# Second layer's mixer: one fp32r matmul per broadcast row, sums of the weights on GpSimd, and a new order of the heads' steps

## The chip, the cores and the metric

The kernel runs on one core of a Trainium2 chip. The metric is the device time of one execution in microseconds, and less is better. The core has a tensor engine (PE, with its weight loads PEld), a vector engine (DVE), a scalar engine (ACT), GpSimd (POOL) and a queue that only starts transfers (SP).

## The reference, cut to what matters

The program is a stack of blocks over 512 tokens of width 1024. The change touches one of them, the mixer of the second layer. It has two halves that share one input projection: a gated linear recurrence (LRU) and an mLSTM with 4 heads of width 128. Their outputs are projected by `w_mix_out` and added to the residual.

```python
b = jnp.cumsum(log_f, axis=-1)
log_d = jnp.where(incl, b[..., :, None] - b[..., None, :] + i_pre[..., None, :], -jnp.inf)
m_loc = jnp.max(log_d, axis=-1)
w_loc = jnp.exp(log_d - m_loc[..., None]) * jnp.einsum('bhnld,bhnsd->bhnls', q, k)
num_loc = jnp.einsum('bhnls,bhnsd->bhnld', w_loc, v)
den_loc = jnp.sum(w_loc, axis=-1)
...
h = num / jnp.maximum(jnp.abs(den), jnp.exp(-m_t))[..., None]
h = h * lax.rsqrt(jnp.mean(h * h, axis=-1, keepdims=True) + NORM_EPS)
return jax.nn.sigmoid(o_pre) * h.reshape(B, T, MLSTM_WIDTH) * norm_g
```

The kernel does not cut the 512 tokens into chunks. It computes the causal weights of a head for all pairs of tokens, so each query needs the sum of its weights over all keys (the denominator), the weighted sum of the values (the numerator), and two numbers of its own: the running maximum M and the number F that gives exp(-m).

## The kernel before

**Projections.** Activations lie transposed, 128 features on the partitions and 512 tokens along the row. Each float32 operand of a large projection is split into two fp32r parts, hi and lo, and a tile of the product is three fp32r matmuls (`mm3`) for each 128 rows of the contraction. ACT makes the hi part of a weight unit (`whi`), DVE the lo part (`wlo`, 128x2048 elements), into two buffers each. Projection tiles go to two of the eight PSUM banks (`of_dense`), everything else in this stage to the other six (`of`), in turn.

**The stage `mix1`.** Each engine has its own program. Inside it, several Python generators (`project`, `lru`, `values`, `gates`, one `head` for each of four heads, on ACT also `convolved`) are merged by `together`: in each round every generator runs to its next `yield`. I call such a round a step; step 0 is the first. `pause(n)` lets n steps go by. So the order of instructions on each engine is written by hand through the numbers given to `head(...)`, and an engine executes it strictly in that order, waiting on semaphores where an input isn't there.

**Steps of PE's `project`.** Steps 0 to 3: tiles x0 to x3 (LRU input). Step 4: the input and forget gates ("if", 4 rows each). Steps 5 to 8: m0 to m3 (mLSTM input). Steps 9 to 12: g0 to g3 (LRU gate, through Gelu). Steps 13 to 16: o0 to o3 (output gate, through Sigmoid). Steps 17 to 24: the eight tiles of the LRU half of the output projection, "lru_out". After all steps come eight tiles "out" for the mLSTM half. Beside them lie, in `head(hd, start, rows, score, value, sums)`: q and k at step `start`, M at `rows`, four blocks of scores at `score`, F with denominator and numerator at `value`, and the sum of squares for the norm at `sums`. On DVE the numbers are `head(hd, conv, dist, weigh, total, out)`, on ACT `head(hd, keys, decay, total, root, out)`.

**One head.** `dist` (DVE, four `ts` instructions) makes M minus the key's number for each block of 128 keys against the later queries: blocks of 512, 384, 256 and 128 columns, 1280 in all, side by side in `pts`. ACT takes the exponential. `weigh` (DVE) multiplies the diagonal part by the causal mask `mca` and the block by the scores in PSUM, block order 0, 1, 3, 2. Denominator and numerator are then float32 matmuls over the four blocks: with `ones` as the weights for the denominator, with `vT` for the numerator. ACT copies or squares the results (step `total`), DVE forms the squares to be summed (`sq`, step `total`), PE sums them over the partitions (`sum`), ACT makes the root, and DVE scales and splits the result (`yb`).

**M and F.** The rows of M and F for the four heads lie on partitions 0 to 3 of `m1` and `fv`. To bring a row to all partitions, PE multiplies it with a 4x128 matrix `hsel` that has ones in the row of the head. This is a float32 matmul with 4 contraction rows and 512 columns, eight of them in the stage.

**What waits for what around the change.** On DVE, `gates` at steps 4 to 6 makes M and F with two scans. At steps 6 to 9 DVE runs the four mLSTM convolutions (`conv4`, four instructions of 128x512 each), which need the copies of m0 to m3 by ACT. ACT's step 8 and 9 hold the LRU's eight exponentials and four Tanh, the split of a weight unit, three Silu, copies of the values and four square roots; at step 10 come the Gelu of g0 and g1, which give their PSUM banks back. GpSimd only starts four loads at the head of the stage, and adds squares for the next norm at its end (`Carry`).

Of the kernel before, what the change touches and what calls it, by code (L numbers as in the profile page):

```python
# [11 lines left out]
P = 128  # L12
T = 512
# [59 lines left out]
def constants():  # L73

    c = {}
    f = np.float32
    half = 128
    inv = (f(10000.0) ** (-np.arange(half, dtype=f) / f(half))).astype(f)
    ang = (np.arange(T, dtype=f)[None, :] * inv[:, None]).astype(f)
    c["cosq"], c["sinq"] = np.cos(ang), np.sin(ang)  # L80
    s = np.arange(P)[:, None].astype(np.float64)
    t = np.arange(T)[None, :].astype(np.float64)
    lgs = [np.log(1.0 - 2.0 ** (-5.0 - h)) for h in range(4)]
    c["dec"] = np.concatenate([np.where(t >= s, np.exp(lg * np.maximum(t - s, 0)), 0.0) / 16.0 for lg in lgs], axis=1)
    inv = (f(10000.0) ** (-np.arange(16, dtype=f) / f(16))).astype(f)
    ang = (np.arange(T, dtype=f)[None, :] * inv[:, None]).astype(f)
    rt, rd = np.zeros((P, T)), np.zeros((P, P))
    rt[:64] = 1.0
    rt[64:80], rt[80:96] = np.cos(ang), np.cos(ang)
    rt[96:112], rt[112:128] = -np.sin(ang), np.sin(ang)  # L90
    for i in range(64, 96):
        rd[i, i] = rd[i, i + 32] = rd[i + 32, i] = rd[i + 32, i + 32] = 1.0
    c["rtab"], c["rdup"] = rt, rd
    a, b = np.arange(P)[:, None], np.arange(P)[None, :]
    same64 = a // 64 == b // 64
    c["m64i"] = same64 & (a <= b)
    ac, bc = np.arange(P)[:, None] % 64, np.arange(64)[None, :]
    c["c16"] = (ac // 16 == bc // 16) & (bc < ac)
    c["c16t"] = (ac // 16 == bc // 16) & (ac < bc)
    c["coff"] = (ac // 16 != bc // 16) & (bc < ac)  # L100
    c["c64s"] = ac < bc
    c["c64i"] = ac <= bc
    c["cid"] = ac == bc
    c["mcau"] = a <= b
    c["bones"] = same64
    c["seg"] = np.broadcast_to((np.arange(T) % 64 != 0)[None, :], (P, T))
    hs = np.zeros((P, 4, P))
    for h in range(4):
        hs[h, h, :] = 1.0
    c["hsel"] = hs.reshape(P, 512)  # L110
    return np.concatenate([np.asarray(c[n], dtype=np.float32) for n, _ in CONSTS], axis=1)
# [288 lines left out]
def build(nc, D, phases):  # L400
    ctx = ExitStack()
    with ctx:
# [2147 lines left out]
        def mix1(ends, prev, nxt):  # L2550
# [8 lines left out]
            qw, qw_src, l_qw = mat("qkv")  # L2559
            hsel, hsel_src, l_hs = con("hsel", "lru")  # L2560
# [5 lines left out]
            iv, fv, m1 = (al(T) for _ in range(3))  # L2566
# [24 lines left out]
            off = [0, 512, 896, 1152]  # L2591

# [9 lines left out]
            def tensor(pe):  # L2602
# [42 lines left out]
                def head(hd, start, rows, score, value, sums):  # L2645
# [3 lines left out]
                    def maxima():  # L2649
                        b = ps.take("M", hd, of=of)  # L2650
                        pe.wait_ge(S.V.of("gates"), l_hs.of("x"), ps.empty("M", hd))
                        pe.mm(b, hsel[0:4, hd * P:(hd + 1) * P], m1[0:4, :]).then_inc(*up(S.P, "M", hd))
# [17 lines left out]
                    pe.mm(b, hsel[0:4, hd * P:(hd + 1) * P], fv[0:4, :]).then_inc(*up(S.P, "F", hd))  # L2670
                    for name, lh in (("den", ones), ("num", None)):
                        b = ps.take(name, hd, of=of)
                        pe.wait_ge(S.V.of("pts", hd), S.A.of("v", 3), ps.empty(name, hd))
                        for j in range(4):
                            nt = T - j * P
                            w = vT[:, j * 512 + hd * P:j * 512 + (hd + 1) * P] if lh is None else lh
                            i_ = pe.mm(b[:, j * P:T], w, pts[:, off[j]:off[j] + nt], j == 0, j == 3)
                        i_.then_inc(*up(S.P, name, hd))
# [5 lines left out]
                together(project(), lru(), values(), gates(), head(0, 10, 10, 11, 13, 15), head(1, 11, 11, 12, 15, 17),  # L2684
                         head(2, 12, 12, 13, 16, 18), head(3, 17, 18, 19, 21, 24))
# [3 lines left out]
            def vector(dve):  # L2689
# [63 lines left out]
                def gates():  # L2753
                    i_g, f_g, a, c, o, m = (x[0:4, :] for x in (iv, fv, t1, t2, one, m1))
                    yield from pause(4)
                    for dst, r, b in ((fv, 32, "b_f"), (iv, 0, "b_i")):
# [16 lines left out]
                    yield  # L2773
                    dve.wait_ge(S.P.of("uT"))
                    dve.cp(uT, ps.ap("uT")[:, 0:16]).then_inc(*up(S.V, "uT", frees=("uT",)))

                def head(hd, conv, dist, weigh, total, out):
# [12 lines left out]
                    for bank, js in enumerate(scores):  # L2790
                        for j, c in js:
# [6 lines left out]
                                *up(S.V, "pts", hd, frees=("s", hd, bank)))  # L2798
                    yield from pause(total - weigh)
# [14 lines left out]
                together(project(), gates(), lru(), head(0, 6, 10, 11, 14, 16), head(1, 7, 11, 12, 16, 18),  # L2814
                         head(2, 8, 12, 13, 17, 19), head(3, 9, 18, 19, 22, 25))
# [3 lines left out]
            def scalar(act):  # L2819
# [88 lines left out]
                def gates():  # L2908
# [6 lines left out]
                    act.act(a, a, ACT.Ln, bias=1.0).then_inc(*up(S.A, "log1p"))  # L2915

                def convolved():
                    yield from pause(9)
                    for hd in range(4):
# [3 lines left out]
                        if hd > 1:  # L2923
                            yield

                def head(hd, keys, decay, total, root, out):
# [9 lines left out]
                    for j in range(4):  # L2936
# [20 lines left out]
                together(project(), convolved(), values(), lru(), gates(), head(0, 10, 10, 13, 15, 16), head(1, 11, 11, 15, 17, 18),  # L2957
                         head(2, 12, 12, 16, 18, 19), head(3, 17, 18, 21, 24, 25))
# [3 lines left out]
            def gpsimd(pool):  # L2962
# [4 lines left out]
                pool.dma(mca, mca_src).then_inc(*l_mc.up("x", by=16))  # L2967
                carry.gpsimd(pool)
# [1101 lines left out]
```

## Time and profile before

| | |
|---|---|
| time, median of 3 runs | 3104.7 us (3102.66 to 3105.78) |
| profiled execution, its own time | 3100.67 us |
| its span in the trace | 3098.9 us |
| PE busy | 2997.8 us (97%), 17696 instructions |
| DVE busy | 1741.0 us (56%) |
| ACT busy | 1272.6 us (41%) |
| POOL busy | 318.4 us (10%) |
| chain that ended last | PE 87%, DVE 6%, ACT 5%, issue 2% |

The stage `mix1` lies between about 1040 and 1243 us of the span. The busy time of PE is modelled from the starts of its matmuls, and neighbouring matmuls overlap in the records; the distance from one start to the next is the better measure of what one costs. One float32 matmul of the program appears as two instructions in the trace, one fp32r matmul as one.

### The profile page before, as it was taken

The numbers are of one execution on the slowest core, as the hardware profiler recorded it, in microseconds if no ns is written. First come the engines' busy times: TensorE is split into PE (matmuls) and PEld (weight loads), VectorE is DVE, ScalarE is ACT, GpSimd is POOL, SyncE is SP. The second block draws the span as 40 slices with busy tenths as digits, with TensorE's granted clock in tenths as the row PEclk, the third lists the DMA queues.
The fourth block names the chain that finished last, engine by engine and source line by source line (L and its number), as shares of the span: only waits on it lengthen the run. The fifth ranks groups of instructions, "written<-read, shape, count | busy, mean of one in ns | idle before, by whom it ended". The sixth has DMA issues, their size and how long they took to land.

```text
span 3098.9 us, 41482 instructions
## 1 busy us (share of the span) xinstructions
PE 2997.8 (97%) x17696; PEld 2469.0 (80%) x17696; DVE 1741.0 (56%) x2154; ACT 1272.6 (41%) x1702; POOL 318.4 (10%) x285
## 2 busy tenths in 40 slices
PE   8988889999999999999999998999999999999999
PEld 5877678778888766778888775689998888878998
DVE  6444454547544775546544745676666453566665
ACT  5443333434322564433322545544444333344443
POOL 1010000100000100000000200124310000013240
PEclk9999999999999999999999999999999999999999
DMA  5341023223332311323332331233332222233331
GB/s 186 113 112 29 29 72 127 96 68 96 95 91 90 111 61 55 109 68 95 95 88 92 92 90 28 55 96 99 105 110 92 85 86 98 69 89 102 100 107 67
DMA packets 340104, 274.89 MB, mean 89 GB/s; under 512 B 28768, under 2 KB 308832, under 8 KB 339408
## 3 DMA queue, kind: packets, MB, share of 16 engines
q1 hardware_dynamic: 335552, 252.83, 27.3%
q0 software_dynamic: 4368, 19.41, 1.9%
q8 instruction: 139, 2.28, 0.3%
q14 instruction: 45, 0.37, 0.0%
HBM read 263.83 MB, written 8.39 MB: 88 GB/s over the span
## 4 chain that ended last, share of the span: by engine, by line
PE 87%; DVE 6%; ACT 5%; issue 2%; POOL 0%; DMA 0%; DVEq 0%; SPq 0%; ACTq 0%; POOLq 0%
PE ps L189 86%; ACT arena L203 2%; ACT whi L206 1%; DVE arena L212 1%; DVE arena L220 1%; DVE wlo L212 1%; PE ps L192 1%; DVE hT L212 1%; DVE xlo L220 0%; ACT L203 0%; POOL arena L212 0%; DVE sml L229 0%; ACT arena L206 0%; DVE split L212 0%; DMA arena<-in_x 0%
## 5 line engine op out<-in xcount | busy, mean ns | idle before, releaser
L189 PE MATMUL ps<-split,whi 128*128 128x512 f32 (+1 forms) x3008 | 888.2, 373 | 14.6 <-DVE hT L212 6.0
L212 DVE TENSOR_TENSOR wlo<-wraw,whi 128x2048 fp32r<-128x2048 f32 (+5 forms) x261 | 565.8, 2170 | 485.1 <-ACT whi L206 484.5
L189 PE MATMUL ps<-xhi,whi 128*128 128x512 f32 (+2 forms) x2040 | 765.4, 380 | 17.4 <-DVE xlo L212 7.1
L189 PE MATMUL ps<-xhi,wlo 128*128 128x512 f32 (+2 forms) x1984 | 741.9, 374 | 0.0
L189 PE MATMUL ps<-xlo,whi 128*128 128x512 f32 (+2 forms) x1944 | 730.1, 376 | 0.0
L189 PEld LDWEIGHTS ps<-split,whi 128*128 128x128 f32 x3008 | 548.8, 189 | 131.2 <-issue 25.0
L206 ACT ACTIVATE whi<-wraw 128x2048 fp32r<-128x2048 f32 (+5 forms) x261 | 457.0, 1754 | 337.6 <-PE ps L189 237.2
L189 PE MATMUL ps<-split,wlo 128*128 128x512 f32 (+1 forms) x1504 | 553.6, 368 | 0.0
L189 PEld LDWEIGHTS ps<-xhi,whi 128*128 128x128 f32 (+1 forms) x2040 | 381.8, 189 | 101.1 <-issue 14.4
L189 PEld LDWEIGHTS ps<-xhi,wlo 128*128 128x128 f32 (+1 forms) x1984 | 374.5, 189 | 69.1 <-issue 5.1
L189 PEld LDWEIGHTS ps<-xlo,whi 128*128 128x128 f32 (+1 forms) x1944 | 365.8, 188 | 68.4
L206 ACT ACTIVATE arena<-ps 128x512 f32<-128x512 f32 (+2 forms) x372 | 185.4, 507 | 453.6 <-PE ps L189 368.0
L189 PEld LDWEIGHTS ps<-split,wlo 128*128 128x128 f32 x1504 | 284.1, 189 | 48.2 <-issue 4.6
L189 PE MATMUL ps<-arena 64*64 64x64 f32 (+8 forms) x4118 | 297.0, 261 | 24.3 <-ACT arena L203 9.3
L212 DVE TENSOR_TENSOR hT<-hT,ps 128x512 f32<-128x512 f32 x264 | 181.1, 686 | 229.0 <-PE ps L189 218.6
L212 POOL TENSOR_TENSOR arena<-arena 128x512 f32<-128x512 f32 x78 | 106.7, 1371 | 1832.7 <-ACT arena L203 1831.8
L189 PEld LDWEIGHTS ps<-arena 64*64 64x64 f32 (+4 forms) x4118 | 212.2, 145 | 99.4 <-issue 52.4
L212 DVE TENSOR_TENSOR arena<-arena,ps 128x256 f32<-128x256 f32 (+4 forms) x256 | 132.2, 527 | 256.3 <-PE ps L189 196.5
L206 ACT ACTIVATE split<-arena 128x512 fp32r<-128x512 f32 (+4 forms) x200 | 153.1, 769 | 218.5 <-DVE arena L212 209.7
L203 ACT ACTIVATE arena<-arena 128x512 f32<-128x512 f32 (+4 forms) x188 | 114.8, 623 | 230.7 <-DVE arena L220 137.2
L212 DVE TENSOR_TENSOR split<-arena,split 128x512 fp32r<-128x512 f32 (+4 forms) x200 | 171.6, 874 | 64.1 <-ACT split L206 61.9
L212 DVE TENSOR_TENSOR arena<-arena 128x512 f32<-128x512 f32 (+3 forms) x200 | 135.4, 687 | 42.4 <-ACT arena L203 20.2
(132 smaller groups left out, 2430.6 us busy)
## 6 DMA issues: line engine op xcount, KB each, us to landing
wraw<-in_ffn_w_up SPq DMA_DIRECT2D x128, 512.0 KB, 5.2
wraw<-in_odd_w_in SPq DMA_DIRECT2D x24, 1024.0 KB, 5.1
wraw<-in_ffn_w_gate SPq DMA_DIRECT2D x44, 512.0 KB, 3.9
wraw<-in_ffn_w_down SPq DMA_DIRECT2D x20, 1024.0 KB, 5.2
wraw<-in_ffn_w_down SPq DMA_DIRECT2D x24, 768.0 KB, 4.4
wraw<-in_xattn_wkv SPq DMA_DIRECT2D x16, 1024.0 KB, 5.7
wraw<-in_xattn_wq SPq DMA_DIRECT2D x8, 1024.0 KB, 5.1
wraw<-in_xattn_wo SPq DMA_DIRECT2D x8, 1024.0 KB, 5.2
```

What stands on the lines that cost most here:

```text
L189: return self.e.matmul(out, lhsT, rhs, start=start, stop=stop, skip_group_check=True)
L192: return self.e.transpose(out, in_, ident)
L203: return self.e.activation(out, in_, f, bias=bias, scale=scale, accum_out=acc)
L206: return self.e.activation(out, in_, ACT.Copy, scale=scale)
L212: return self.e.tensor_tensor(out, a, b, op)
L220: return self.e.scalar_tensor_tensor(out=out, in0=a, scalar=s, in1=b, op0=op0, op1=op1)
```

## The change

All of it is in `mix1` and in the constant `hsel`.

- **Rows M and F.** `hsel` gets ones also on partitions 32 to 35. ACT copies it once as fp32r (`pick`, 128x512). DVE clears a tile of 128x1024 (`rows_split`), ACT copies M and F of all heads (`both`, 4x1024) rounded to fp32r onto partitions 0 to 3, DVE subtracts to get the rest, and ACT copies the rest onto partitions 32 to 35. Each M or F of a head is now one fp32r matmul over 128 contraction rows, and waits for this chain instead of for `gates`.
- **Denominator.** GpSimd adds the four blocks of weights of a head into `hh` (128x512) with four instructions: 128 columns (block 0, times the mask once more), 384 columns (blocks 0 and 1), 128 columns (block 3), 256 columns (block 2). PE then does one float32 matmul of 512 columns with `ones` in place of four with 1280 columns together, and does it behind the numerator instead of ahead of it.
- **Order.** On PE the sum of head 0 moves from step 15 to 14, F, numerator and denominator of head 1 from 15 to 14, and the sum of head 3 from 24 to 23. On DVE the convolution of head 2 moves from step 8 to 6 and that of head 3 from 9 to 10, `total` of head 0 from 14 to 13 and its `out` from 16 to 15, and `total` of head 3 from 22 to 21. On ACT the copies of the values now stand ahead of the three Silu, the Silu of head 3 moves from step 10 to 15, the output step of head 0 from 16 to 15, the root of head 2 from 18 to 17 and the q and k copies of head 3 from 17 to 18.

```diff
-        hs[h, h, :] = 1.0
+        hs[h, h, :] = hs[32 + h, h, :] = 1.0
...
-                        pe.wait_ge(S.V.of("gates"), l_hs.of("x"), ps.empty("M", hd))
-                        pe.mm(b, hsel[0:4, hd * P:(hd + 1) * P], m1[0:4, :]).then_inc(*up(S.P, "M", hd))
+                        pe.wait_ge(S.A.of("rows_lo"), ps.empty("M", hd))
+                        pe.mm(b, pick[:, hd * P:(hd + 1) * P], rows_split[:, T:2 * T]).then_inc(*up(S.P, "M", hd))
...
-                    pe.mm(b, hsel[0:4, hd * P:(hd + 1) * P], fv[0:4, :]).then_inc(*up(S.P, "F", hd))
-                    for name, lh in (("den", ones), ("num", None)):
-                        b = ps.take(name, hd, of=of)
-                        pe.wait_ge(S.V.of("pts", hd), S.A.of("v", 3), ps.empty(name, hd))
-                        for j in range(4):
-                            nt = T - j * P
-                            w = vT[:, j * 512 + hd * P:j * 512 + (hd + 1) * P] if lh is None else lh
-                            i_ = pe.mm(b[:, j * P:T], w, pts[:, off[j]:off[j] + nt], j == 0, j == 3)
-                        i_.then_inc(*up(S.P, name, hd))
+                    pe.mm(b, pick[:, hd * P:(hd + 1) * P], rows_split[:, 0:T]).then_inc(*up(S.P, "F", hd))
+                    b = ps.take("num", hd, of=of)
+                    pe.wait_ge(S.V.of("pts", hd), S.A.of("v", 3), ps.empty("num", hd))
+                    for j in range(4):
+                        nt = T - j * P
+                        i_ = pe.mm(b[:, j * P:T], vT[:, j * 512 + hd * P:j * 512 + (hd + 1) * P], pts[:, off[j]:off[j] + nt],
+                                   j == 0, j == 3)
+                    i_.then_inc(*up(S.P, "num", hd))
+                    b = ps.take("den", hd, of=of)
+                    pe.wait_ge(S.G.of("total", hd), ps.empty("den", hd))
+                    pe.mm(b, ones, hh).then_inc(*up(S.P, "den", hd))
...
-                together(project(), lru(), values(), gates(), head(0, 10, 10, 11, 13, 15), head(1, 11, 11, 12, 15, 17),
-                         head(2, 12, 12, 13, 16, 18), head(3, 17, 18, 19, 21, 24))
+                together(project(), lru(), values(), gates(), head(0, 10, 10, 11, 13, 14), head(1, 11, 11, 12, 14, 17),
+                         head(2, 12, 12, 13, 16, 18), head(3, 17, 18, 19, 21, 23))
...
+                    dve.wait_ge(S.V.own(), S.P.of("norm", "sum"))
+                    dve.zero(rows_split.bitcast(F32)).then_inc(*up(S.V, "rows"))
...
+                    dve.wait_ge(S.A.of("rows_hi"), S.V.own())
+                    dve.tt(rest, both, rows_split[0:4, :].bitcast(F32), ALU.subtract).then_inc(*up(S.V, "rows_lo"))
...
-                together(project(), gates(), lru(), head(0, 6, 10, 11, 14, 16), head(1, 7, 11, 12, 16, 18),
-                         head(2, 8, 12, 13, 17, 19), head(3, 9, 18, 19, 22, 25))
+                together(project(), gates(), lru(), head(0, 6, 10, 11, 13, 15), head(1, 7, 11, 12, 16, 18),
+                         head(2, 6, 12, 13, 17, 19), head(3, 10, 18, 19, 21, 25))
...
+                    yield
+                    act.wait_ge(l_hs.of("x"))
+                    act.copy(pick, hsel).then_inc(*up(S.A))
+                    act.wait_ge(S.V.of("gates"))
+                    act.copy(rows_split[0:4, :], both).then_inc(*up(S.A, "rows_hi"))
+                    yield
+                    act.wait_ge(S.V.of("rows_lo"))
+                    act.copy(rows_split[32:36, :], rest).then_inc(*up(S.A, "rows_lo"))
...
+                        if hd == 2:
+                            yield from pause(5)
...
-                together(project(), convolved(), values(), lru(), gates(), head(0, 10, 10, 13, 15, 16), head(1, 11, 11, 15, 17, 18),
-                         head(2, 12, 12, 16, 18, 19), head(3, 17, 18, 21, 24, 25))
+                together(project(), values(), convolved(), lru(), gates(), head(0, 10, 10, 13, 15, 15), head(1, 11, 11, 15, 17, 18),
+                         head(2, 12, 12, 16, 17, 19), head(3, 18, 18, 21, 24, 25))
...
+                for hd, (hh, _, pts) in enumerate(mbufs):
+                    first = pts[:, 0:P]
+                    pool.wait_ge(S.V.of("pts", hd, 1))
+                    pool.tt(hh[:, 0:P], first, mca, ALU.mult).then_inc(*up(S.G))
+                    pool.tt(hh[:, P:T], pts[:, P:T], pts[:, off[1]:off[1] + T - P], ALU.add).then_inc(*up(S.G))
+                    for j in (3, 2):
+                        pool.wait_ge(S.V.of("pts", hd, j), S.G.own())
+                        pool.tt(hh[:, j * P:T], hh[:, j * P:T], pts[:, off[j]:off[j] + T - j * P], ALU.add).then_inc(
+                            *up(S.G, "total", hd))
```

## Rows read from the trace of the kernel before

**Rows 1.** Busy time of each engine by stretch; start:end, length, then microseconds busy.
```profile
1063.00:1100.00 37.00, 37.00 (x151) 25.66 (x150) 33.07 (x46) 20.48 (x25) 0.00 (x0) 1.00 0.28 85
...
1115.50:1120.30 4.80, 0.56 (x3) 0.04 (x1) 3.42 (x4) 4.76 (x8) 0.00 (x0) 0.74 0.63 218
...
1120.30:1124.30 4.00, 4.00 (x10) 3.14 (x11) 3.75 (x6) 2.23 (x4) 0.00 (x0) 0.50 0.01 4
```

**Rows 2.** Chain that ended last, this stage: start, length, engine and operation.
```profile
1098.85 0.60 ACT arena L206
...
1100.76 4.28 ACT arena L203 x8
...
1119.55 0.61 ACT arena L203
...
1120.29 100.80 PE ps L189 x370
```

**Rows 3.** Timeline of PE: start, length, operation, count, wait in brackets.
```profile
1098.65 0.39 PE L189 MATMUL ps<-xhi,whi 128*128 128x512 f32 x1
...
1143.53 0.47 PE L189 MATMUL ps<-xhi,whi 128*128 128x512 f32 x1
...
1148.62 0.39 PE L189 MATMUL ps<-xhi,wlo 128*128 128x512 f32 x1
1148.85 0.39 PE L189 MATMUL ps<-xlo,whi 128*128 128x512 f32 x1
1149.16 1.12 PE L189 MATMUL ps<-arena 4*128 4x512 f32 x2
1150.21 2.42 PE L189 MATMUL ps<-arena,ones 128*128 128x512 f32 x8
1152.47 4.48 PE L189 MATMUL ps<-arena 128*128 128x512 f32 x16
...
1157.03 0.40 PE L189 MATMUL ps<-xhi,wlo 128*128 128x512 f32 x1
...
1187.99 1.02 PE L189 MATMUL ps<-arena,ones 128*128 128x512 f32 x2
1188.84 1.88 PE L189 MATMUL ps<-arena 128*128 128x512 f32 x4
...
1193.39 1.13 PE L189 MATMUL ps<-arena,ones 128*128 128x512 f32 x2
...
1222.51 0.51 PE L189 MATMUL ps<-split,whi 128*128 128x512 f32 x1 [0.74 <-ACT xf L203]
```

**Rows 4.** Groups by shape: busy microseconds, mean nanoseconds of one, idle before.
```profile
L235 DVE MEMSET arena<- 128x512 f32 x1 | 0.5, 485 | 0.0
...
L212 DVE TENSOR_TENSOR arena<-arena 128x1024 f32<-128x1024 f32 x8 | 9.8, 1222 | 0.1
...
L206 ACT ACTIVATE split<-arena 128x1024 fp32r<-128x1024 f32 x8 | 8.5, 1062 | 14.8 <-DVE arena L212 14.8
```

**Rows 5.** Timeline of DVE in the same stage.
```profile
1089.98 2.33 DVE L220 SCALAR_TENSOR_TENSOR arena<-arena,par 128x512 f32<-128x512 f32 x3
1092.22 2.29 DVE L212 TENSOR_TENSOR wlo<-wraw,whi 128x2048 fp32r<-128x2048 f32 x1
...
1139.14 1.92 DVE L217 TENSOR_SCALAR arena<-ps,sml 128x512 f32<-128x512 f32 x4
...
1192.64 0.69 DVE L212 TENSOR_TENSOR arena<-arena 128x512 f32<-128x512 f32 x1
```

**Rows 6.** Timeline of ACT in the same stage.
```profile
1142.79 1.09 ACT L203 ACTIVATE arena<-ps 128x512 f32<-128x512 f32 x2
```

**Rows 7.** Timeline of all engines where POOL adds squares at the stage's end.
```profile
1232.76 0.75 DVE L220 SCALAR_TENSOR_TENSOR xlo<-hT,par,xhi 128x512 fp32r<-128x512 f32 x1
...
1234.36 1.28 POOL L212 TENSOR_TENSOR arena<-arena 128x512 f32<-128x512 f32 x1 [189.01 <-ACT arena L203]
1234.41 1.78 DVE L220 SCALAR_TENSOR_TENSOR xlo<-hT,par,xhi 128x512 fp32r<-128x512 f32 x1
```

More of the change, by code:

```diff
@@ L2559, in mix1 @@
             qw, qw_src, l_qw = mat("qkv")
+            hsel_at = at[0]
             hsel, hsel_src, l_hs = con("hsel", "lru")
@@ L2565, in mix1 @@
             og, vT = al(2048), al(2048)
-            iv, fv, m1 = (al(T) for _ in range(3))
+            iv = al(T)
+            f_at = at[0]
+            fv, m1 = al(T), al(T)
             t_at = at[0]
@@ L2591, in mix1 @@
             off = [0, 512, 896, 1152]
+            pick = split[:, hsel_at:hsel_at + 512]
+            rows_at = NORM_AT + 2 * T
+            rows_split = split[:, rows_at:rows_at + 2 * T]
+            both = arena[0:4, f_at:f_at + 2 * T]
+            rest_at = t_at
+            rest = arena[0:4, rest_at:rest_at + 2 * T]
             scores = [[(0, 0)], [(1, 0), (3, 384)], [(2, 0)]]
@@ L2798, in head @@
                                 *up(S.V, "pts", hd, frees=("s", hd, bank)))
+                            S.V.mark("pts", hd, j)
                     yield from pause(total - weigh)
```

## The prediction

> **What bounds the kernel now.** I read the page first: PE is busy 97% of the span and 87% of the last chain. Only one stage changes, so I then took the table of busy time by stretch for it, the chain of waits inside it, and the timelines of the engines. Between 1063 and 1100 us PE is busy all 37.00 us, ACT 20.48 and DVE 33.07 [rows 1]: PE sets the pace, DVE is near it. Then the chain changes engine. ACT copies m3 at 1098.85 and reaches the first Gelu, which frees the bank that g2 needs, at 1119.55; g2 starts at 1120.29 [rows 2]. PE is busy only 0.56 of the 4.80 us before that, and its granted clock is 0.50, the 1.2 GHz level, in the 4.00 us behind it, in which 10 instructions run [rows 1]. From there the chain is 100.80 us of PE alone, 370 instructions [rows 2], and its next visible wait is 0.74 us at 1222.51, for ACT's root of head 3 [rows 3]. So PE work behind 1120.29 counts one for one, and PE work between 1098.65 and 1120.29 counts nothing as long as ACT's chain stays as it is.
>
> **Row matmuls.** Ordinary fp32r matmuls start 0.23 us apart (1148.62, 1148.85) [rows 3]. The two instructions of a 4-row F start at 1149.16, what follows at 1150.21: 1.05 us. A float32 matmul of 128 rows and 512 columns takes 0.85 (1187.99 to 1188.84) [rows 3]. The whole group F, denominator, numerator, scores takes from 1148.85 to 1157.03, 8.18 us, less two ordinary starts 7.72; its 512+1280+1280+1280 columns at 0.85 per 512 would be 7.23, so about 0.45 is lost somewhere in a group with an F [rows 3]. One replacement by an fp32r matmul (0.23) thus saves at least 0.85-0.23=0.62, at most 0.85+0.45-0.23=1.07; by plain starts 0.82. I take 0.95, since the loss stands only where a 4-row operand is. Eight are replaced; M of head 0 is at step 10, ahead of 1120.29, and its saving only lengthens that wait. Seven count: 6.6 us (bounds 4.3 and 7.5).
>
> **Denominator.** Before, 1150.21 to 1152.47, 2.26 us; after, 0.85 [rows 3]: 1.41, or 1.28 if I scale by columns. Four times 1.3 is 5.2 (bounds 5.1 and 5.6).
>
> **Wait at the end.** The bank of head 3's sum held back the fourth tile of "out" by 0.74 us [rows 3]. The sum now lies one step (12 fp32r matmuls, 2.7 us) earlier, the root is done before the tile comes: 0.7 saved; bounds 0 and 0.74. Together 12.5.
>
> **What is added.** DVE: a memset of twice 128x512 (0.49 each, so 0.9) and a subtraction of 1024 columns, 1.22; ACT: a 128x512 copy (0.6) and two of 1024 columns, 1.06 each [rows 2, 4]; I take 4 partitions at the price of 128, they can't be more. All lie at steps 4 to 6 on both engines. On ACT, busy 20.48 of 37.00 there [rows 1], they go into waits for PE. M of head 0 comes only at step 10, so its new chain is done some 20 us early. On DVE they aren't free: 2.1 us more, and the convolution of head 2 now stands at step 6 in front of the `wlo` of g0, which began at 1092.22 [rows 5]. It takes 2.9 us (three instructions 2.33, one shorter), and can't start before m2 is copied: PE ends m2 24 starts of 0.23 ahead of the end of m3, near 1093.2, and the copy adds 0.6 to 0.8 [rows 2, 3, 5]. Behind head 0's convolution, itself some 2 us later, I put that `wlo` at 1097.5 to 1099.8 (2.29 long), against PE's need at 1098.65 [rows 3]: a new stall of about 1.1 us at g0. I cost it at nothing, because it only takes from the 4.2 us that PE waits before 1120.29. What would lose that cover is a delay of ACT's exponentials: the last two of the eight need DVE's `taken` of block 3, which I place two short instructions behind the `wlo`, at 1100.9. The eight began at 1100.76 and took 4.28 [rows 2], so the seventh comes near 1104, 3 us later. ACT's chain itself (exponentials, Tanh, `whi`, Silu, value copies, square roots, Gelu) holds the same instructions in another order, so g2 starts at 1120.3 again, with the same half clock behind it.
>
> **New waits behind 1120.29.** Moving with PE's time:
> - o0 needs the bank of g2's Gelu. Before, Gelu began at 1142.79 (two in 1.09, so the first ended at 1143.3) and o0 at 1143.53: no slack [rows 3, 6]. PE now gets there 1.9 us earlier. The Gelu follows ACT's decay of head 1, that DVE's `dist` of head 1 (1139.14 [rows 5]). DVE has lost head 3's convolution from in front of its `wlo` and ACT a Silu with two table loads, so I have `dist` 2.4 us earlier: 0 to 0.5 us of stall.
> - Sum of head 0, a step earlier: slack 1.7 us by my walk through both engines, 0.3 us with contention.
> - Sum of head 2: its squares ended at 1193.33, PE began at 1193.39 [rows 3, 5]; ACT's `num2` now waits for numerator and denominator in new order, PE is 2.2 us sooner within that step pair, DVE 1.3 to 1.8: stall 0.4 (bounds 0 and 1.5).
> - Keys of head 3 behind a root that itself waits for PE's step 18: 0.15.
> - Numerator of head 3: by my walk DVE's last weight and PE come together; no slack, see next.
>
> **GpSimd's adds.** The trace has no 128- to 384-column add on POOL; 512 columns take 1.28 [rows 7], so by columns 0.3, 1.0, 0.3, 0.6, with fixed cost at most 1.28 each. The last (block 2) ends 0.7 us behind DVE's last weight, the numerator covers it with 2.1 us. But there is a collision: a DVE instruction of 0.75 us (1232.76) takes 1.78 when it starts 0.05 us behind a POOL add of 1.28 (1234.36, 1234.41) [rows 7], one has waited for the other. So DVE's mask multiplications of blocks 3 and 2 will wait for POOL's 128 and 384 columns: up to 1 us more for each head's weights (bounds 0 and 2.3). The Trainium skill says the same ("SBUF — State Buffer", section "SBUF: two separate sides"): GpSimd and a DVE instruction with two SBUF inputs share a port pair under an exclusive lock, and the loser blocks fully. Here the trace agrees, and the rule speaks against adds on GpSimd beside DVE; without the collision the gain would be about 1.3 us more. For heads 0 to 2 most of this lies in slack; for head 3 PE waits about 1.0 at the numerator.
>
> Stalls: 0.4+0.3+0.4+0.15+1.0 and 0.4 for small ones I can't place = 2.7. Gain 12.5-2.7=9.8 us. Against the profiled execution that is 3100.7 to 3090.9 (span 3089.1); the median of runs lies 4.0 above it, so 3104.7-9.8=**3094.9**.
>
> **Rivals.**
> - *Fewer stalls.* All of the 4-row loss goes (7.5), denominators 5.6, end 0.74, 0.4 of stalls: 13.4 less, 3091.3. For it: slack of many us before most values. Against: the tight places above. Chance 0.18.
> - *The lock and the tight order eat half.* DVE 1 to 2 us late for each head, sums of heads 0 and 2 and the numerator of head 3 late in turn, one wait long enough to bring half clock (10 instructions in 4.00 us against 2.3 costs 1.7 [rows 1]): stalls of 7.5, gain 5, 3099.7. Chance 0.20, half of it within 0.2%.
> - *Something else paces the second half.* ACT and DVE are so tied to their step order that PE's freed time becomes waiting: 3104. Against it: in the 100.80 us behind 1120.29 the chain never left PE [rows 2]. Chance 0.05.
> - *Slower.* The `wlo` of g0 and `taken` come so late that ACT's chain starts late. It decides from 3.0 us of delay of `taken` on, and the gain is gone at 3.0+9.8=12.8 us; at 20 us of delay the time is 3104.7+7=3112. DVE would have to stand that long at head 2's convolution, that is m2 copied after 1106; ACT is idle 16.5 of 37.00 us there [rows 1]. Chance 0.03.
>
> **How the numbers follow.** The forecast has 0.54 with its own range 3092.5 to 3097.5. Range for 8 in 10: down to 3090.6, a little under the second case, up to 3100.5, over the third. 0.2% is 6.2 us, about what a measurement can tell from no change, so faster means under 3098.5: 0.54+0.18+0.10=0.82, same 0.10+0.05=0.15, slower 0.03.
>
> **What the next profile would show.** Right: no 4-row matmuls on PE, M and F at 0.23, `ones` with 2 instructions between numerator and scores; POOL with 16 more instructions; g2 still near 1120; the chain PE alone from there, ending 9 to 12 us earlier; no bank wait at "out". A DVE mask multiplication beside POOL over 0.28. Wrong: g2 starting well before or after 1120.3, since I cost all of steps 4 to 10 at nothing; a half clock in a second place; PE waiting for POOL, that is for `total`.

## The result: 3087.5 us, 16 us less by the medians and 11 in the changed stage

| | before | after |
|---|---|---|
| first comparison, median (range) | 3103.68 (3102.63 to 3105.78, 4 runs) | 3087.51 (3082.72 to 3089.65, 4 runs) |
| ratio | | 0.9947, interval 0.9932 to 0.9962 |
| second comparison, with e2 | 3101.01 (27 runs) | 3089.8 (5 runs), 0.9962, 0.9950 to 0.9975 |
| third comparison, with e9 | 3102.57 (13 runs) | 3090.89 (5 runs), 0.9963, 0.9951 to 0.9976 |
| span of the first trace | 3098.9 | 3087.9 |

The changed kernel is faster, as forecast: by 0.5%, with an interval clear of 1. The first comparison, for which the forecast was made, lies 3.1 us under the lower end of the range (3090.6). Of the two repeats one lies 0.8 us under that end and one 0.3 us inside; as gains, 11.2 and 11.7 us, both lie well inside the 4.2 to 14.1 us that the range stands for. The two first traces differ by 11.0 us, not by 16.2. Where the other 5 us come from is the main question of what follows.

The page of the changed kernel, busy time of each engine:

```profile
PE 2984.7 (97%) x17664; PEld 2463.0 (80%) x17664; DVE 1742.6 (56%) x2156; ACT 1274.6 (41%) x1705; POOL 331.0 (11%) x301
```

PE lost 13.1 us of work in 32 instructions, POOL got 16 instructions and 12.6 us. Timeline of PE after the change: the norm's sum at the head of the stage, the first matmul of g0 and of g2, the group with F of head 0, the ends of that of head 2, the sum of head 2, F, numerator and denominator of head 3, and the first matmul of the next stage:

```profile
1042.78 1.88 PE L189 MATMUL ps<-arena,ones 128*128 128x512 f32 x4
...
1099.57 0.50 PE L189 MATMUL ps<-xhi,whi 128*128 128x512 f32 x1 [0.99 <-DVE wlo L212]
...
1120.05 0.47 PE L189 MATMUL ps<-xhi,whi 128*128 128x512 f32 x1 [3.77 <-ACT arena L203]
...
1146.27 0.39 PE L189 MATMUL ps<-xlo,whi 128*128 128x512 f32 x1
1146.49 0.40 PE L189 MATMUL ps<-split 128*128 128x512 f32 x1
1146.73 2.32 PE L189 MATMUL ps<-arena 128*128 128x512 f32 x8
1148.88 1.02 PE L189 MATMUL ps<-arena,ones 128*128 128x512 f32 x2
1149.74 2.32 PE L189 MATMUL ps<-arena 128*128 128x512 f32 x8
1151.72 0.58 PE L189 MATMUL ps<-xhi,whi 128*128 128x512 f32 x1
1152.14 0.40 PE L189 MATMUL ps<-xhi,wlo 128*128 128x512 f32 x1
...
1172.39 0.40 PE L189 MATMUL ps<-split 128*128 128x512 f32 x1
...
1175.24 0.80 PE L189 MATMUL ps<-split,whi 128*128 128x512 f32 x1
...
1184.32 1.12 PE L189 MATMUL ps<-arena,ones 128*128 128x512 f32 x2 [0.37 <-DVE arena L212]
...
1196.22 0.39 PE L189 MATMUL ps<-split 128*128 128x512 f32 x1
1196.65 2.42 PE L189 MATMUL ps<-xf,arena 128*128 128x512 f32 x8
1200.32 1.12 PE L189 MATMUL ps<-arena,ones 128*128 128x512 f32 x2 [1.24 <-POOL arena L212]
1200.88 0.80 PE L189 MATMUL ps<-split,whi 128*128 128x512 f32 x1
...
1232.77 0.39 PE L189 MATMUL ps<-xhi,whi 128*128 128x512 f32 x1
```

The group that took 8.18 us in [rows 3] now takes 1152.14-1146.27=5.87. The wait for g0's weights came in front and the wait ahead of g2 shrank to 3.77, as forecast, so g2 starts 77.27 us behind the norm's sum. The bank wait of 0.74 at the end of [rows 3] is gone, and one for POOL stands at head 3. From the norm's sum to the next stage it is 1232.77-1042.78=189.99 us. Before, that stage ran from 1042.98 to:

```profile
1244.17 0.39 PE L189 MATMUL ps<-xhi,whi 128*128 128x512 f32 x1
```

that is 201.19 us. The changed stage is 11.2 us shorter. This measure is "the stage" below; over two traces of the kernel before and three of the changed one it repeats to 0.04 and 0.13 us.

What held POOL up at head 3, in the timeline of POOL and in that of DVE, after:

```profile
1195.43 0.46 POOL L212 TENSOR_TENSOR arena<-xf,arena 128x128 f32<-128x128 f32 x1 [34.98 <-DVE xf L212]
1195.85 1.09 POOL L212 TENSOR_TENSOR arena<-xf 128x384 f32<-128x384 f32 x1
...
1197.08 3.19 POOL L212 TENSOR_TENSOR arena<-arena,xf 128x128 f32<-128x128 f32 x2
```

```profile
1195.26 0.28 DVE L212 TENSOR_TENSOR xf<-xf,arena 128x128 f32<-128x128 f32 x1
...
1195.79 0.28 DVE L212 TENSOR_TENSOR xf<-xf,arena 128x128 f32<-128x128 f32 x1
1196.18 0.42 DVE L212 TENSOR_TENSOR xf<-xf,ps 128x256 f32<-128x256 f32 x1
1196.70 0.69 DVE L212 TENSOR_TENSOR hT<-hT,ps 128x512 f32<-128x512 f32 x1
1197.31 2.38 DVE L212 TENSOR_TENSOR wlo<-wraw,whi 128x2048 fp32r<-128x2048 f32 x1
```

The groups by shape on POOL, 1130 to 1205 us, give the last add (256 columns) of head 3 and of the other three heads:

```profile
L212 POOL TENSOR_TENSOR arena<-arena,xf 128x256 f32<-128x256 f32 x1 | 2.6, 2587 | 0.1
L212 POOL TENSOR_TENSOR arena<-arena 128x256 f32<-128x256 f32 x3 | 2.2, 726 | 0.4
```

DVE's weight split started at 1197.31, 0.37 us ahead of that add (1197.08+3.19-2.59=1197.68). The add took 2.59 us in place of 0.73, and PE waited. From F to the first matmul behind the denominator head 3 takes 1200.88-1196.22=4.66 us, the same instructions of head 2 take 1175.24-1172.39=2.85. So 1.8 us are lost at head 3, more than the 1.24 in the bracket. The bracket counts from the modelled end of the matmul before, so the distance between starts is again the better price.

### The profile page after: what moved, and what is told of

It is laid out like the page before. It is cut to its first block, busy times and chain, and to the rows that moved or that the text cites. A ratio compares the mean times of both kernels' runs of the same rounds, so it can differ in the third digit from the quotient of the medians.

```text
span 3087.9 us, 41454 instructions
## 1 busy us (share of the span) xinstructions
PE 2984.7 (97%) x17664; PEld 2463.0 (80%) x17664; DVE 1742.6 (56%) x2156; ACT 1274.6 (41%) x1705; POOL 331.0 (11%) x301
## 4 chain that ended last, share of the span: by engine, by line
PE 86%; DVE 6%; ACT 5%; issue 2%; POOL 1%; DMA 0%; DVEq 0%; SPq 0%; ACTq 0%; POOLq 0%
PE ps L189 85%; ACT arena L203 2%; ACT whi L206 1%; DVE arena L220 1%; DVE arena L212 1%; DVE wlo L212 1%; PE ps L192 1%; DVE hT L212 1%; POOL arena L212 1%; ACT L203 0%; DVE sml L229 0%; DVE xlo L220 0%; DVE split L212 0%; ACT arena L206 0%; ACT split L206 0%
## 5 line engine op out<-in xcount | busy, mean ns | idle before, releaser
L189 PE MATMUL ps<-arena 64*64 64x64 f32 (+7 forms) x4102 | 289.0, 260 | 24.3 <-ACT arena L203 9.3
L212 POOL TENSOR_TENSOR arena<-arena 128x512 f32<-128x512 f32 (+1 forms) x90 | 114.8, 1279 | 1773.8 <-ACT arena L203 1665.7
```

What stands on the lines that cost most here:

```text
L189: return self.e.matmul(out, lhsT, rhs, start=start, stop=stop, skip_group_check=True)
L212: return self.e.tensor_tensor(out, a, b, op)
```

## The experiments

The stage in every trace, in us, from the first matmul of the norm's sum to the first of the next stage. "g2" is the start of g2 behind the norm's sum:

| kernel | g2 | stage | medians, ratio to before (interval) |
|---|---|---|---|
| before | 77.31 | 201.19 | |
| e1, before again | 77.32 | 201.15 | 1.0001 (0.9992 to 1.0010) |
| after | 77.27 | 189.99 | 0.9947 (0.9932 to 0.9962) |
| e2, after again | 77.32 | 190.03 | 0.9962 (0.9950 to 0.9975) |
| e9, after a third time | 77.34 | 190.12 | 0.9963 (0.9951 to 0.9976) |
| e3, rows only | 77.30 | 196.42 | 0.9985 (0.9976 to 0.9994) |
| e4, order only | 77.31 | 199.76 | 0.9995 (0.9987 to 1.0004) |
| e5, denominators only | 77.33 | 196.51 | 0.9981 (0.9972 to 0.9990) |
| e6, no adds on POOL | 77.32 | 188.55 | 0.9960 (0.9945 to 0.9975) |
| e7, convolution back | 77.32 | 190.06 | 0.9960 (0.9946 to 0.9974) |
| e8, denominator of head 3 later | 77.32 | 188.95 | 0.9961 (0.9946 to 0.9975) |
| e10, Gelu first | 74.37 | 193.55 | 0.9972 (0.9962 to 0.9983) |
| e11, Gelu first and e8 | 74.35 | 192.35 | 0.9966 (0.9953 to 0.9978) |
| e12, wide float32 rows | 77.31 | 193.08 | 0.9967 (0.9955 to 0.9979) |

The stage tells 0.2 us apart where the medians don't tell 3: e6, e7 and e8 have ratios of 0.9960 to 0.9961 and stages of 188.55 to 190.06.

### e1, e2, e9: both kernels again

> The kernel before, unchanged, for a second trace. My theory: the gain in the one pair of traces (11.0 us) is smaller than the gain in the medians (16.2 us) because executions of one kernel differ in where the PE clock falls to 1.2 GHz behind a wait. Then this trace, set beside the first, has the same stage times within 0.3 us except where the granted clock differs, and its total lies 1 to 4 us above the first trace's 3100.7. Rival: all stages are equal and the whole span differs by a constant factor.

> The changed kernel, unchanged, for a second trace and more times. Measured times so far spread over 3082.7 to 3089.7. My theory: as for the kernel before, the spread is half-clock stretches outside the changed stage; inside the stage the time from g2's start to the end of the output projection is that of the first trace within 0.3 us. Gain over the kernel before in the medians 11 to 16 us. Rival: the spread comes from the changed stage itself (a wait for GpSimd of varying length).

> The changed kernel once more. The first comparison gave a median gain of 16.2 us, the second 11.2. My theory: the change itself is worth the 11.0 us that its stage loses in both pairs of traces, and the rest of the first comparison is half-clock stretches of 1.7 us each that one execution has and another has not, in stages that the change does not touch; then this comparison gives 10 to 13 us. Rival: the change also makes half-clock stretches in later stages rarer; then it gives 14 us or more again.

The stage is 201.19 and 201.15 before, 189.99, 190.03 and 190.12 after, so next to nothing of the scatter is in it. The starts of the instructions outside it, set side by side over two traces of the kernel before, keep the same distance over long stretches and then jump; at 1044 us e1 is 1.83 us ahead of the first trace, at 1983 us it is 0.08 behind. The large jumps, 1.0 to 1.6 us each, lie where the granted clock differs; smaller ones, up to 0.8 us, stand elsewhere too. Busy time by stretch, 465 to 485 us, ahead of the stage; columns as in [rows 1], the clock is the third number from the end. The changed kernel, then e1, then e2:

```profile
465.00:485.00 20.00, 18.24 (x274) 17.45 (x272) 9.64 (x10) 7.79 (x11) 1.62 (x3) 0.91 0.21 68
```

```profile
465.00:485.00 20.00, 18.24 (x300) 17.33 (x297) 10.63 (x11) 8.29 (x11) 1.62 (x3) 1.00 0.25 79
```

```profile
465.00:485.00 20.00, 18.24 (x299) 17.31 (x299) 10.40 (x11) 8.39 (x11) 1.62 (x3) 1.00 0.24 79
```

The work there is the same program in all three. In each trace I counted the stretches under 0.98 in windows of 5 us: 28.9 and 30.6 us of missing clock before, 26.9, 27.1 and 30.2 after, nearly always in pieces of 1.7 us. Two traces of one kernel differ by about as much as two traces of different kernels. The gain is 11.2 us in the second comparison and 11.7 in the third, so the rival of e9 (14 or more again) falls. e1's own time, 3101.07, is only 0.4 above that of the first trace, where 1 to 4 were expected.

### e3, e4, e5: the three parts alone

```diff
 e3 and e5: together(...) on PE, DVE and ACT as before
 e3: for name, lh in (("den", ones), ("num", None)) as before, no adds on POOL
 e5: pe.mm(b, hsel[0:4, hd * P:(hd + 1) * P], m1[0:4, :]) and its like as before
 e4: both as before, only the numbers of head(...), pause(5) and values() ahead of convolved() as after
```

> Only the rows M and F change (one fp32r matmul each, with their chain on DVE and ACT); denominators and order as before. My theory: seven of eight replacements count, 0.95 us each, 6.6 us less inside the stage. If the loss of about 0.45 us in a group with F does not belong to the 4-row operand: 4.3 to 5.7 us. Rival: the added work on DVE and ACT delays ACT's chain to Gelu and eats most of it, under 3 us.

> Only the denominators change (GpSimd adds, one matmul behind the numerator); rows and order as before. My theory: PE loses 4 times 1.3 to 1.4 us, less what waits for GpSimd; inside the stage 4 to 5.5 us less. Rival: in the old order GpSimd's adds hold DVE up enough that under 3 us are left.

> Only the order of the heads' steps changes; rows and denominators as before. My theory: no PE work goes away, so only the wait of 0.74 us at the end of the stage goes and the wait for the g0 weights (about 1 us) comes in front of the wait that hides it: 0 to 1 us less, the same within measurement. Rival: the order is where the unforecast 5 us of gain come from, 3 to 6 us less.

Stage: rows 4.8 us less, denominators 4.7, order 1.4; together 10.9 of the 11.1 to 11.2. The order is not the source of the unforecast 5 us. Rows alone give less than seven times 1.02 us (the price comes below), and the timeline of PE in e3 shows where most of the difference went:

```profile
1145.41 0.47 PE L189 MATMUL ps<-xhi,whi 128*128 128x512 f32 x1 [1.46 <-ACT arena L203]
```

This is o0, waiting for the Gelu of g2 to free its bank. It starts 100.53 us behind the norm's sum, in the first trace of before 100.55 (1143.53 in [rows 3]), so the savings of M for heads 1 and 2 are lost there. In the changed kernel o0 starts at 98.17: the new order lets ACT's Gelu come earlier. The five others at 1.02 are 5.1; 0.4 of them is lost at head 3, where PE reaches the denominator before DVE's weights are there (F to denominator 0.51 us, 1203.92 to 1204.43, where 0.23 is usual behind an fp32r matmul). That leaves 4.7 of the 4.8.

In e5 the starts behind each of the four groups with a denominator come 1.29, 1.29, 1.31 and 1.26 us sooner, 5.15 in all; 0.5 is given back where the sum of head 2 waits for DVE.

The order gives 1.4 us, a little over the 0 to 1 expected. Of these, 1.0 is the bank wait at the end: before, the matmuls on both sides of the one at 1222.51 [rows 3] are 1.48 us apart, where two ordinary starts make 0.46:

```profile
1221.37 0.40 PE L189 MATMUL ps<-split,whi 128*128 128x512 f32 x1
...
1222.85 0.39 PE L189 MATMUL ps<-split,wlo 128*128 128x512 f32 x1
```

The other 0.4 is at o0. In e4 g2 is 7.15 us long, in the first trace of before 7.58; the granted clock over it is 0.76 in e4 and 0.71 there. In e1 g2 has 7.14 too, without any change, but there o0 takes it back, so that the stage of e1 is the same as in the first trace:

```profile
1141.70 0.47 PE L189 MATMUL ps<-xhi,whi 128*128 128x512 f32 x1 [0.40 <-ACT arena L203]
```

e4 has no such wait. So in the kernel before ACT's Gelu already set the start of o0, and the new order is what frees it.

### e6, e7, e8: GpSimd's share, and what is covered

```diff
 e6
-                    pe.wait_ge(S.G.of("total", hd), ps.empty("den", hd))
-                    pe.mm(b, ones, hh).then_inc(*up(S.P, "den", hd))
+                    pe.wait_ge(ps.empty("den", hd))
+                    pe.mm(b, ones, pts[:, 0:T]).then_inc(*up(S.P, "den", hd))
 (and none of the four adds; the sums over blocks 1 to 3 are left out of the output)
 e7
-                         head(2, 6, 12, 13, 17, 19), head(3, 10, 18, 19, 21, 25))
+                         head(2, 8, 12, 13, 17, 19), head(3, 10, 18, 19, 21, 25))
 e8
+                    if hd == 3:
+                        yield
                     b = ps.take("den", hd, of=of)
 (and the pause behind the denominator of head 3 one step shorter)
```

> The changed kernel without GpSimd's adds: the denominator's matmul reads the weights of block 0 alone, so the sums over the other blocks are left out of the output. It prices the adds. My theory: the wait of 1.24 us for GpSimd at head 3 goes and DVE's mask multiplications are short again; the stage is 1 to 2 us shorter than in the changed kernel. Rival: the adds cost nothing, since PE only waits for DVE's weights, 0 to 0.3 us.

> The changed kernel with the denominator of head 3 one output tile later on PE. My theory: GpSimd's last add for head 3 is held up by DVE's split of a weight unit, and PE's wait of 1.24 us for it is covered by the tile; the stage is 1.0 to 1.3 us shorter. Rival: the later denominator delays the sum of head 3 and gives all of it back.

> The changed kernel with the convolution of head 2 back at step 8 on DVE. My theory: PE's wait of 0.99 us for the g0 weights goes, the wait in front of g2 grows by as much, and g2 starts at the same time within 0.3 us; total the same within 0.5 us. Rival: the convolution at step 8 delays the square roots and g2 with them, 1 to 3 us more.

Without the adds the stage is 1.4 to 1.5 us shorter, and all of it lies in the group of head 3:

```profile
1196.61 0.39 PE L189 MATMUL ps<-split 128*128 128x512 f32 x1
1197.04 2.42 PE L189 MATMUL ps<-xf,arena 128*128 128x512 f32 x8
1199.30 1.02 PE L189 MATMUL ps<-xf,ones 128*128 128x512 f32 x2
1199.76 0.80 PE L189 MATMUL ps<-split,whi 128*128 128x512 f32 x1
```

From F to the first matmul behind the denominator it is 3.15 us there, 1.5 less than the 4.66 of the changed kernel. The 0.3 left over the 2.85 of head 2 is not POOL's: PE waits a little for DVE's weights at the numerator, with and without the adds (F to numerator 0.43 us in both). e8 keeps the adds, moves the denominator of head 3 behind one tile, and gets 1.0 to 1.1 back; the wait for POOL is gone, and a wait for DVE comes at the last sum, 0.16 in its bracket and 0.4 by the starts. By the stage it beats both kernels (188.95 against 190.03); by medians (3089.58) it can't be told from the changed one. In e7 the wait for g0's weights is gone, the one ahead of g2 is 4.33, and g2 starts at 77.32: the stall at g0 is covered, as the prediction had it.

e7's trace is also the best witness on the scatter. Its span is 3084.0 us, 3.9 less than that of the changed kernel, with the same stage (190.06), and it is 4.06 us ahead already where the stage begins, after identical work. Side by side, three half-clock pieces of the changed kernel's trace are missing in e7 (near 280, 303 and 474 us) and one is there that the other hasn't (near 655); each moves the starts by 1.5 to 1.6 us, together 3.0 of the 4.06. The last 1.0 comes in steps of 0.2 to 0.8 that I can't place. Busy time by stretch around the first two, the changed kernel first, then e7:

```profile
270.00:290.00 20.00, 16.50 (x263) 12.51 (x259) 11.88 (x20) 10.79 (x15) 0.00 (x0) 0.91 0.01 2
290.00:320.00 30.00, 26.04 (x451) 20.91 (x449) 13.19 (x25) 6.86 (x12) 0.00 (x0) 0.94 0.06 19
```

```profile
270.00:290.00 20.00, 16.50 (x298) 13.01 (x294) 13.64 (x21) 10.79 (x15) 0.00 (x0) 1.00 0.01 2
290.00:320.00 30.00, 26.03 (x441) 20.56 (x442) 12.42 (x25) 7.69 (x13) 0.00 (x0) 1.00 0.06 20
```

### e10, e11: shorten ACT's chain to the first Gelu

```diff
                 def convolved():
-                    yield from pause(9)
+                    yield from pause(10)
...
-                            yield from pause(5)
+                            yield from pause(4)
 PE  head(0, 10, 10, 11, 13, 14)      ->  head(0, 11, 11, 12, 13, 14)
 DVE head(0, 6, 10, 11, 13, 15)       ->  head(0, 6, 11, 12, 13, 15)
 ACT head(0, 10, 10, 13, 15, 15)      ->  head(0, 11, 11, 13, 15, 15)
```

> The changed kernel with the Silu of heads 0 to 2 behind the first Gelu on ACT (step 10 in place of 9) and q, k, M and scores of head 0 one step later. In all traces so far g2 starts 77.3 us after the norm's sum, with PE idle 3.8 to 4.3 us before it: ACT's chain sets it. My theory: a table load and three Silu, 2.95 us, leave that chain, g2 starts 2.5 to 3 us sooner, and if the wait becomes short enough the half clock behind it goes too, 1.7 us more: 2.5 to 4.7 us less than the changed kernel. Rival: the keys of head 0 come late and PE waits at the scores instead, 0 to 1 us less.

> The kernel with the Gelu first and, in addition, the denominator of head 3 one tile later. My theory: both gains add, 3.5 to 6 us less than the changed kernel. Rival: the second one is taken back at the end of the stage, and the sum is that of the Gelu alone.

g2 starts 2.9 us sooner, as long as the three Silu and their table load take on ACT (1.67+1.28 us). This shows that ACT's chain sets it. But the stage is 3.5 us longer than the changed kernel's. PE's timeline, and the busy time by stretch right behind its second wait:

```profile
1118.02 0.47 PE L189 MATMUL ps<-xhi,whi 128*128 128x512 f32 x1 [2.80 <-ACT arena L203]
...
1125.17 1.88 PE L189 MATMUL ps<-arena 128*128 128x512 f32 x4
1126.49 0.79 PE L189 MATMUL ps<-split 128*128 128x512 f32 x1
1127.12 1.88 PE L189 MATMUL ps<-arena 128*128 128x512 f32 x4
...
1141.30 1.12 PE L189 MATMUL ps<-arena 128*128 128x512 f32 x2 [2.27 <-DVE arena L212]
```

```profile
1141.30:1145.30 4.00, 3.74 (x6) 1.78 (x7) 3.65 (x9) 1.10 (x2) 2.68 (x4) 0.64 0.00 0
```

Three things take the gain back. First, q, k and M of head 0 stood at step 10, under PE's wait for ACT, where they cost nothing; a step later they lie behind g2 (1125.17 to 1127.12) and cost their 1.95 us. Second, head 0's weights are late for the numerator at step 13: 2.27 us of wait and a smaller one of 0.26 behind it. Third, a second half clock follows that wait, 1.7 us. With the 2.9 us of g2 that makes 3.3 of the 3.5. The expectation had none of the three. The half clock behind g2 stayed too, although the wait there fell to 2.80 us. In e11 the later denominator of head 3 takes 1.2 us off, about what it took off in e8, so the two edits add; the stage stays 2.4 us longer than the changed kernel's, where 3.5 to 6 us less were expected.

### e12: contraction rows or number type

```diff
-                        pe.mm(b, pick[:, hd * P:(hd + 1) * P], rows_split[:, T:2 * T]).then_inc(*up(S.P, "M", hd))
+                        pe.mm(b, hsel[:, hd * P:(hd + 1) * P], rows_split[:, T:2 * T].bitcast(F32)).then_inc(*up(S.P, "M", hd))
 (F likewise; ACT's copy of hsel into pick is gone)
```

> The changed kernel with the row matmuls for M and F as float32 over the same 128 rows (constant with ones in both places, no fp32r copy of it). It separates the number of contraction rows from the number type. In the traces a 4-row float32 matmul costs 1.03 us more than the fp32r one. My theory: 0.4 of it belongs to the 4-row operand, so that here seven matmuls cost 0.62 each more than in the changed kernel and the stage is 4.3 us longer than its. Rival: all of it belongs to the type and its change, and the stage is 7 us longer.

Stage 193.08, 3.05 us over the changed kernel. F and numerator of head 0 on PE:

```profile
1149.89 1.02 PE L189 MATMUL ps<-split,arena 128*128 128x512 f32 x2
1150.75 2.32 PE L189 MATMUL ps<-arena 128*128 128x512 f32 x8
```

From one to the other it is 0.86 us, against 0.24 in the changed kernel (1146.49, 1146.73): 0.62 more. Seven of them are 4.3. The wait for POOL at head 3 is 0.47 in place of 1.24, 0.8 back, and PE's small wait at the numerator of head 3 is gone, 0.3 back; 0.2 I can't place. A 4-row float32 matmul costs 1.02 more than the fp32r one (next section), a 128-row float32 one 0.62 more. So 0.4 us of each old row matmul came with its 4 rows, not with float32. It is not shown whether the 4 rows themselves cost it or the change from 128 rows to 4 and back, since every 4-row matmul of the stage stands alone among 128-row ones. For the change speaks that it isn't all inside: F started 0.31 us behind the matmul ahead of it, where 0.23 is usual (1148.85, 1149.16 in [rows 3]).

## Why the prediction was right on the stage and wrong on the range

The prediction gave 9.8 us of gain and a range from 3090.6 us up. The stage gave 11.2, the first comparison 16.2. Term by term:

**Row matmuls.** Taken as 0.95 each, 6.6 in all. The group with F lost 8.18-5.87=2.31, which holds one F and one denominator; less 1.29 for the denominator (e5) it is 1.02 for F. The group behind g2, with M and no denominator, went from 5.59 us to 4.57, so M costs 1.02 less. On PE before and after:

```profile
1127.64 0.40 PE L189 MATMUL ps<-xlo,whi 128*128 128x512 f32 x1
...
1133.23 0.39 PE L189 MATMUL ps<-xhi,wlo 128*128 128x512 f32 x1
```

```profile
1126.99 0.40 PE L189 MATMUL ps<-xlo,whi 128*128 128x512 f32 x1
...
1131.56 0.40 PE L189 MATMUL ps<-xhi,wlo 128*128 128x512 f32 x1
```

Seven times 1.02 is 7.2, inside the bounds 4.3 and 7.5. The assumption behind 0.95, that the loss belongs to the 4-row operand, is borne out by e12.

**Denominator.** Taken as 1.3, measured 1.26 to 1.31 in e5: 5.2 us.

**Wait at the end.** Taken as 0.7, by the bracket; by the starts it was 1.0 (e4).

**Steps 4 to 10 at nothing.** Right wherever ACT's chain was left alone: g2 at 77.3, and PE's wait for g0's weights 0.99 (forecast 1.1).

**o0.** Taken as a stall of 0 to 0.5, counted as 0.4. It was a gain of 0.3: the half clock cost g2 0.4 us less than in the first trace of before (7.17 us long in place of 7.58), and with the new order o0 took only 0.1 of it back.

**New waits.** Taken as 2.7 with o0. By the starts they are 2.5: 0.5 at the sum of head 2 (0.4 forecast), 0.2 at the scores of head 3, 1.8 at head 3's numerator and denominator (1.0 forecast), none at the sum of head 0 or at the keys of head 3. So their sum was nearly right by luck, since the mechanism at head 3 was another. DVE's mask multiplications kept their 0.28 us beside POOL's adds. Instead POOL's last add waited for DVE's weight split, and PE stood 1.5 us at the denominator and only 0.3 at the numerator, which e6 shows not to be POOL's. "PE waiting for POOL" was one of the prediction's own signs of being wrong. By the Trainium skill ("SBUF — State Buffer", "SBUF: two separate sides") whichever of the two starts first holds the ports for its whole instruction. The prediction used this with GpSimd first; here DVE was first, and the add's 2.59 us in place of 0.73 agree.

The sum with the measured terms is 7.2+5.2+1.0+0.3-2.5=11.2 us, as in the stage; the prediction had 9.8. The difference is mostly the row matmuls (0.6), the wait at the end (0.3) and o0 (0.7 from its 0.4 of stall to 0.3 of gain).

**The rivals.** "Fewer stalls" had 13.4 and "the lock eats half" 5; the 11.2 of the stage lies between the forecast and the first. Something else pacing the second half does occur, at o0 in e1 and in e3, where two of the seven savings are lost. The new order cured it before it could show in the whole change. The slower one didn't occur: the stall that the convolution at step 6 made at g0 lay in covered time (e7).

**The step that failed** stands under "How the numbers follow": the prediction set the median of the runs a constant 4.0 us above the trace, put the scatter of the medians at nothing, and took the range from the mechanism alone. But the first four runs of the changed kernel have their median 2.1 us under its own first trace (3089.65), and the runs of before had theirs 3.0 above its trace (3100.67). That is the 5 us between the medians and the traces. Of the 7.4 us by which the forecast missed, 4.0+2.1=6.1 are this offset and the rest is the mechanism. Two more comparisons gave 11.2 and 11.7 us, so it doesn't belong to the change. In the traces most of such an offset is half-clock pieces that one execution has and another hasn't, in stages the change doesn't touch. They shift one execution by 4 us (e7 against after), and the medians of the changed kernel moved by up to 3.4 us from comparison to comparison, those of before by up to 2.7. A range of 3090.6 to 3100.5 around 3094.9 left 4.3 us below. The undersized terms of the mechanism used 1.4 of them, and the scatter of both medians did the rest. That the first comparison came out as far off as this is chance; the two later ones, taken as gains, would have been in the range.

What stays open: of the first comparison's runs of the changed kernel only one was traced, the slowest of the four. That the faster ones had fewer half-clock pieces is inferred, not shown. For it speak e7 and their granted clock, 0.993 in the two fastest (3082.72 and 3085.49) against 0.992 in the traced one; 0.001 of that clock is 3.1 us of the span. Single executions like these two occur with other kernels too, each at a higher granted clock than most: 3090.86 in e3 (median 3096.95), 3091.29 in e5 (3096.73), 3096.41 of before in the third comparison (3102.57). Nor is it shown what decides whether a piece occurs.

## What to carry to other kernels

In a program whose PE is nearly always busy, measure a change inside its own stage, between two instructions that both kernels have. Here that repeats to 0.1 us where medians of 4 to 27 runs move by 2 to 3. And give a range for a median of few runs the scatter of such medians on top of that of the mechanism. Price an operation from the distance over a whole group of matmuls, with the ordinary spacing taken off: the 4-row matmul looked like 1.05 us by its start and cost 1.25 (1.02 more than the 0.23 of the fp32r one). The same goes for waits: the bracket said 0.74 at the end and 1.24 at head 3, the starts 1.0 and 1.5. Before moving work a step later, see whether it stood under a wait where it cost nothing (e10). When adds go to GpSimd, look for the next large DVE instruction with two SBUF inputs behind their producer; if it starts first, the last add waits for all of it, and one other tile on PE in between covers that (e8).

## What the runs showed of the hardware that was not expected

- One and the same program loses clock in other places from one execution to the next: pieces at the 1.2 GHz level mostly move what follows by 1.4 to 1.6 us each. e7's trace has two fewer ahead of the stage than the changed kernel's, 3.0 us of the 4.06 by which it is ahead there.
- A float32 matmul with 4 contraction rows, standing among matmuls of 128 rows, costs 0.4 us more than one with 128, at 128 weight columns and 512 moving columns (1.02 and 0.62 us over the fp32r one, e3 and e12).
- A DVE subtraction of 128x2048 (2.38 us) held a POOL add of 256 columns for 1.86 us. When the add was first, the subtraction lost less: at head 2 it started at 1159.99, 0.26 us behind the add of 0.73, and took 2.61 us in place of 2.29. DVE multiplications of 128x128 next to POOL's adds lost nothing measurable (0.28 us with and without them).
- The half clock behind g2 came after a wait of 2.80 us (e10) as well as after 4.25 (e1), and another one behind a wait of 2.27 (e10).
